# Pre-tiled weights for the cast copies, another buffer layout in the first batch of tiles, and a last norm in halves

## The edit

Four things change. The casts read weights that the host has laid out in the order of the bf16 copy, so that one piece is a run of whole rows (8 or 16 KB of float32 each) in place of many short ones. In the first batch the third v buffer (gv) moves to another region (the wad[5] region), and the vn tiles of three of the five tiles share one region (wad[7]); the later load of w_ada pieces into wst, which takes over those regions, then follows other tiles. x of tiles 2 and 3 is loaded after the four pieces of v's weights, where x of tile 2 stood after the second piece. The last group's final norm works by halves of 512 columns, its last three steps of the second matmul finish one tile ahead of the other, and one tile's additions go to VectorE.

```diff
             load_w(n)
-            if n in (1, 3, 4):
-                load_x({1: 2, 3: 3, 4: 4}[n])
+            if n == 3:
+                load_x(2)
+                load_x(3)
+            if n == 4:
+                load_x(4)
         for j in (2, 3, 0, 1):
...
             if kind == "q":
-                dst, c0, rr = wq_d[h][j][:, 2 * m:2 * m + 2, :], (0, 1024, 2048)[j] + h * 256, R("wq_d", h, j, m)
+                ps_ = slice(32 * m, 32 * m + 32)
+                dst, src, rr = wq_d[h][j][ps_].rearrange("p a b -> p (a b)"), w_qkv[h][j][ps_], R("wq_d", h, j, m)
             else:
-                dst, c0, rr = wg_d[h][:, 2 * m:2 * m + 2, j * 256:(j + 1) * 256], (3072, 6144)[j] + h * 256, R("wg_d", h, j, m)
-            DMA("pool", dst, w_in[m * 256:(m + 1) * 256, c0:c0 + 256].rearrange("(kc p) n -> p kc n", p=128), [], [rr], gs_, pace=after)
+                ps_ = slice(64 * j + 16 * m, 64 * j + 16 * m + 16)
+                dst, src, rr = wg_d[h][ps_].rearrange("p a b -> p (a b)"), w_og[h][ps_], R("wg_d", h, j, m)
+            DMA("pool", dst, src, [], [rr], gs_, pace=after)
             return True
...
         SCH.alias([("wad", 6)], [("gu", 2, 0), ("gu", 2, 1), ("gu", 3, 0), ("gu", 3, 1)])
-        SCH.alias([("wad", 7)], [("gv", 2, 0), ("gv", 2, 1), ("vn", 2), ("vn", 3)])
+        SCH.alias([("wad", 7)], [("vn", 2), ("vn", 3), ("vn", 4)])
         gu += [xbuf[0][:, 0, :], xbuf[0][:, 1, :], wad[5][:, 0:1024]]
-        gv.append(xbuf[1][:, 0, :])
-        vx = xbuf[1][:, 1, :].bitcast(BF16)
-        vn += [vx[:, 0:1024], vx[:, 1024:2048], wad[5][:, 1024:1536].bitcast(BF16)]
+        gv.append(wad[5][:, 1024:2048])
+        vx = wad[7].bitcast(BF16)
+        vn += [vx[:, j * 1024:(j + 1) * 1024] for j in range(3)]
         TB = 5
...
             y_out(i)
-        SCH.alias([("wad", kc) for kc in range(5)] + [("gu", 4, 0), ("gu", 4, 1), ("vn", 4)], [("hT", i) for i in range(8, 32)])
-        SCH.alias([("gu", 2, 0), ("gu", 2, 1), ("gu", 3, 0), ("gu", 3, 1), ("gv", 2, 0), ("gv", 2, 1), ("vn", 2), ("vn", 3)], [("wst",)])
+        SCH.alias([("wad", kc) for kc in range(5)] + [("gu", 4, 0), ("gu", 4, 1), ("gv", 2, 0), ("gv", 2, 1)], [("hT", i) for i in range(8, 32)])
+        SCH.alias([("gu", 2, 0), ("gu", 2, 1), ("gu", 3, 0), ("gu", 3, 1), ("vn", 2), ("vn", 3), ("vn", 4)], [("wst",)])
         load_const(1)
...
             for m in range(2):
-                casts.append((wo_d[j][:, 4 * m:4 * m + 4], w_out[m * 512:(m + 1) * 512, j * 512:(j + 1) * 512].rearrange("(kc p) n -> p kc n", p=128), R("wo_d", j, m)))
+                casts.append((wo_d[j][64 * m:64 * m + 64].rearrange("p a b -> p (a b)"), w_out[j][64 * m:64 * m + 64], R("wo_d", j, m)))
         for j in range(8):
             for m in range(2):
-                casts.append((w1_d[j][:, 4 * m:4 * m + 4], w1[m * 512:(m + 1) * 512, j * 512:(j + 1) * 512].rearrange("(kc p) n -> p kc n", p=128), R("w1_d", j, m)))
+                casts.append((w1_d[j][64 * m:64 * m + 64].rearrange("p a b -> p (a b)"), w1[j][64 * m:64 * m + 64], R("w1_d", j, m)))
             for m in range(2):
-                r0 = j * 512 + m * 256
-                casts.append((w2_d[j][:, 2 * m:2 * m + 2], w2[r0:r0 + 256, :].rearrange("(f p) n -> p f n", p=128), R("w2_d", j, m)))
+                casts.append((w2_d[j][64 * m:64 * m + 64].rearrange("p a b -> p (a b)"), w2[j][64 * m:64 * m + 64], R("w2_d", j, m)))
 
...
 
-        def ffn2(g, ft):
+        def ffn2(g, ft, ss_=(0, 1)):
             bk = ft % 4
-            for s_ in range(2):
+            for s_ in ss_:
                 for hh in range(2):
...
                 out_ops.append(DMA("sp", out[ts_, :], tf[s_], rt, [R("out", i)], ob_sem[s_]))
+
+        def final_last(g, s_):
+            kg = g % 2
+            i = 2 * g + s_
+            so = (i % 32) * 8
+            X = xg[kg][s_]
+            hv = [slice(hh * 512, (hh + 1) * 512) for hh in range(2)]
+            for hh, cs in enumerate(hv):
+                TT("dve", tf[s_][:, cs], banks[4 + 2 * s_ + hh][:, :], g2s[:, cs], ALU.mult, [PB(4 + 2 * s_ + hh), R("g2s")], [R("tf", s_, hh)])
+                TT("dve" if s_ else "pool", X[:, cs], tf[s_][:, cs], X[:, cs], ALU.add, [R("tf", s_, hh), R("xg", kg, s_)], [R("xl", s_, hh)])
+                ACTF(tf[s_][:, cs], X[:, cs], AF.Square, [R("xl", s_, hh)], [R("tf", s_, hh), R("s5", so, hh)],
+                     accum_out=sm4[:, so + 3 + hh:so + 4 + hh])
+            TS("dve", sm4[:, so + 6:so + 7], sm4[:, so + 3:so + 4], sm4[:, so + 4:so + 5], 1.0 / D, ALU.add, ALU.mult,
+               [R("s5", so, 0), R("s5", so, 1)], [R("v5", so)])
+            TS("dve", sm4[:, so + 6:so + 7], sm4[:, so + 6:so + 7], EPS, None, ALU.add, None, [R("v5", so)], [R("v5", so)])
+            RSTD(sm4[:, so + 6:so + 7], sm4[:, so + 5:so + 6], R("v5", so), R("r5", so))
+            for hh, cs in enumerate(hv):
+                STT(tf[s_][:, cs], X[:, cs], sm4[:, so + 5:so + 6], nfs[:, cs], ALU.mult, ALU.mult,
+                    [R("xl", s_, hh), R("r5", so), R("nfs")], [R("tf", s_, hh)])
+                out_ops.append(DMA("sp", out[i * 128:(i + 1) * 128, cs], tf[s_][:, cs], [R("tf", s_, hh)], [R("out", i, hh)], (ob_sem, mxi_sem)[hh][s_]))
 
...
                     ffn1(nx, ft - 30)
-                ffn2(g, ft)
+                if nx is not None or ft < 29:
+                    ffn2(g, ft)
+                elif ft == 31:
+                    for s_ in range(2):
+                        for f_ in (29, 30, 31):
+                            ffn2(g, f_, (s_,))
+                        final_last(g, s_)
                 if ft == 1 and n > 0:
                     fn()
-            evac(g)
-        final(order_g[-1])
+            if nx is not None:
+                evac(g)
         return finish(nc, SCH, esem, out_ops)
...
         "bsp": np.ascontiguousarray(np.asarray(b_s[0], f).T),
-        "w_out": np.ascontiguousarray(w_out[0], dtype=f),
-        "w1": np.ascontiguousarray(w1[0], dtype=f),
-        "w2": np.ascontiguousarray(w2[0], dtype=f),
+        "w_qkv": np.stack([np.stack([kp(w_in[0][:, c0 + h * 256:c0 + h * 256 + 256]) for c0 in (0, 1024, 2048)]) for h in range(4)]),
+        "w_og": np.stack([kp(np.concatenate([w_in[0][:, c0 + h * 256:c0 + h * 256 + 256] for c0 in (3072, 6144)], axis=1)) for h in range(4)]),
+        "w_out": np.stack([kp(w_out[0][:, j * 512:(j + 1) * 512]) for j in range(2)]),
+        "w1": np.stack([kp(w1[0][:, j * 512:(j + 1) * 512]) for j in range(8)]),
+        "w2": np.stack([kp(w2[0][j * 512:(j + 1) * 512]) for j in range(8)]),
         "nfgb": bc(normf_g),
```

More of the change, by code:

```diff
@@ L262, in build_program @@
     w_gt = din("w_gt", [128, 128])
+    w_qkv = din("w_qkv", [4, 3, 128, 2048])
+    w_og = din("w_og", [4, 128, 4096])
     bifb = din("bifb", [128, 512])
@@ L270, in build_program @@
     bsp = din("bsp", [128, 8])
-    w_out = din("w_out", [D, D])
-    w1 = din("w1", [D, 4 * D])
-    w2 = din("w2", [4 * D, D])
+    w_out = din("w_out", [2, 128, 4096])
+    w1 = din("w1", [8, 128, 4096])
+    w2 = din("w2", [8, 128, 4096])
     nfgb = din("nfgb", [128, D])
```

## What the kernel has to compute

```
mod = silu(c) @ w_ada + b_ada                   # shift, scale, gate for two sub-layers
h   = rmsnorm(x) * (1 + sc1) + sh1
z   = h @ w_in                                  # q, k, v, o, u, v_b, two merge gates, 16 gate columns
A   = bidirectional chunkwise mLSTM(conv(q), conv(k), v)     # 4 heads of 256, normed, * sigmoid(o)
B   = gelu(u) * (w_s mixed over 128 positions, layernorm(gelu(v_b)))
x   = x + g1 * ((sigmoid(gA) * A + sigmoid(gB) * B) @ w_out)
x   = x + g2 * (relu(modulate(rmsnorm(x)) @ w1)^2 @ w2)
out = rmsnorm(x)
```

## Baseline

| what | value |
|---|---|
| time, median of 3 runs | 2370.88 us (2370.76 to 2378.68) |
| profiled execution: its own time, span of its slowest core | 2383.2 us, 2381.6 us |
| TensorE busy | 2219.5 us (93%) |
| VectorE, ScalarE, GpSimd busy | 1403.2, 1129.8, 948.9 us |
| GpSimd's DMA queue (software_dynamic) | 36960 packets, 29.66 MB, 13.4% of 16 engines |

### Profiler output for the unedited kernel

How to read it: one execution, slowest core, us unless ns; L and a number is a source line. 1 busy time by engine, 2 the same in 40 slices (tenths; PEclk the granted TensorE clock), 3 DMA queues, 4 the chain that set the end, 5 groups by cost and what they waited for, 6 DMA issues and landing times.

```text
span 2381.6 us, 49251 instructions; the slowest of 8 cores (2346.8 to 2381.6 us)
## 1 busy us (share of the span) xinstructions
PE 2219.5 (93%) x15036; PEld 1339.7 (56%) x15036; DVE 1403.2 (59%) x3065; ACT 1129.8 (47%) x2274; POOL 948.9 (40%) x1154
## 2 busy tenths in 40 slices
PE   5989999979899999999867999999999999999997
PEld 1444545446566555555523566666666666666664
DVE  2757787768788878878758733343333334333432
ACT  4644554378676666666535533333333333333332
POOL 1646666112377666656646612212222222212221
PEclk7999999999999999999979999999999999999998
DMA  9645454225866755645666620111111111111000
GB/s 303 175 92 143 124 139 125 76 37 81 84 82 84 133 96 96 146 87 100 113 158 189 201 84 30 48 54 54 54 50 50 54 54 54 54 54 54 30 17 36
DMA packets 141937, 219.96 MB, mean 92 GB/s; under 512 B 15655, under 2 KB 96103, under 8 KB 136686
## 3 DMA queue, kind: packets, MB, share of 16 engines
q1 hardware_dynamic: 104718, 187.16, 25.2%
q0 software_dynamic: 36960, 29.66, 13.4%
HBM read 196.08 MB, written 79.71 MB: 116 GB/s over the span
## 4 chain that ended last, share of the span: by engine, by line
PE 75%; DVE 8%; DMA 7%; issue 6%; POOL 2%; ACT 1%; DVEq 0%; SPq 0%; POOLq 0%; ACTq 0%
PE ps L359 73%; DVE arena L399 5%; PE ps L371 2%; DMA hf_d<-arena 2%; POOL arena L394 1%; ACT arena L379 1%; DMA arena<-w_vum 1%; DVE arena L394 1%; DMA mixa_d<-arena 1%; DMA arena<-x 1%; DMA mix_d<-arena 1%; DMA arena<-wg_d 1%; DMA arena<-hf_d 1%; DMA w_d<-w 0%; DVE arena L391 0%
## 5 line engine op out<-in xcount | busy, mean ns | idle before, releaser
L359 PE MATMUL ps<-arena 128*128 128x512 bf16 (+7 forms) x14012 | 2176.9, 321 | 129.5 <-DVE arena L399 46.9
L359 PEld LDWEIGHTS ps<-arena 128*128 128x128 bf16 (+1 forms) x14012 | 1279.3, 98 | 986.7 <-issue 227.8
L394 POOL TENSOR_TENSOR arena<-arena 128x1 f32<-128x1 f32 (+3 forms) x648 | 697.5, 1084 | 1057.6 <-ACT arena L379 352.9
L399 DVE SCALAR_TENSOR_TENSOR arena<-ps,arena 128x256 bf16<-128x256 f32 (+6 forms) x1474 | 606.1, 414 | 635.0 <-ACT arena L379 489.4
L379 ACT ACTIVATE arena<-ps 128x256 f32<-128x256 f32 (+2 forms) x972 | 496.7, 524 | 848.5 <-PE ps L359 719.3
L379 ACT ACTIVATE arena<-arena 128x514 bf16<-128x514 f32 (+5 forms) x558 | 403.7, 733 | 266.0 <-DVE arena L399 98.3
L399 DVE SCALAR_TENSOR_TENSOR arena<-arena 128x256 bf16<-128x256 f32 (+3 forms) x257 | 271.6, 1057 | 63.8 <-POOL arena L394 24.4
L379 ACT ACTIVATE arena<-ps,arena 128x512 f32<-128x512 f32 (+3 forms) x512 | 252.9, 519 | 117.2 <-DVE arena L1049 31.6
L394 DVE TENSOR_TENSOR arena<-ps,arena 128x512 bf16<-128x512 f32 (+4 forms) x294 | 169.2, 583 | 104.4 <-PE ps L359 102.2
L391 POOL TENSOR_SCALAR arena<-arena 128x1 f32<-128x1 f32 (+2 forms) x317 | 152.1, 482 | 149.4 <-ACT arena L379 121.2
L399 DVE SCALAR_TENSOR_TENSOR arena<-arena,ps 128x514 f32<-128x514 f32 x240 | 178.7, 745 | 28.4 <-PE ps L359 25.0
(11 more groups left out here) (17 smaller groups left out, 86.8 us busy)
## 6 DMA issues: line engine op xcount, KB each, us to landing
arena<-x SPq DMA_DIRECT2D x64, 512.0 KB, 4.6
arena<-w_ada SPq DMA_DIRECT2D x8, 2048.0 KB, 10.2
hf_d<-arena SPq DMA_DIRECT2D x128, 128.0 KB, 4.1
arena<-hf_d SPq DMA_DIRECT2D x128, 128.0 KB, 3.3
w_d<-w POOLq DMA_DIRECT2D x32, 512.0 KB, 8.6
out<-arena SPq DMA_DIRECT2D x32, 512.0 KB, 3.2
arena<-w_d SPq DMA_DIRECT2D x13, 1024.0 KB, 5.9
arena<-w_vum SPq DMA_DIRECT2D x12, 1024.0 KB, 16.9
```

Source lines behind the costliest of these rows:

```text
L359: ins = e.matmul(o_, l_, r_, start=st, stop=sp)
L394: return E(eng, lambda e, o_=o_, a_=a_, b_=b_, op=op: e.tensor_tensor(o_, a_, b_, op), reads, writes, 0.6 if op == ALU.pow else vcost(eng, ...
L399: e.scalar_tensor_tensor(o_, a_, sc, b_, op0, op1), reads, writes, vcost("dve", o_))
```

## Expected

The prediction took the kernel as bound by TensorE, busy for 2219.5 of 2381.6 us. Its terms summed as 2370.9 - 15 - 4 - 1 - 5 = 2346 us, range 2327 to 2362.

## On the chip

The edit saved 0.81% of the run time.

The kernel became faster: the ratio to the time before is 0.9919, 95% interval 0.9895 to 0.9943, which on a median of 2371.3 us before is 2352.1 us, 19 us less. The profiled execution took 2355.5 us, with a span of 2353.9 us on its slowest core. Two of the four executions after ran with the four cores of one die at a granted clock of 0.83 to 0.87 and took 2600 and 2663 us; executions of this kind are left out of every time and ratio here, on both sides.

What follows compares the result with a forecast made beforehand.

Steps and rivals of the forecast that it cites:

- The middle stage, "15 us of the 100": Between 450 and 1420 us: of 100 us of TensorE idle time, shorter waits for small transfers win 15 us.
- The packet price, "a quarter of the share or less": Weight casts on GpSimd's queue: 120 ns a packet plus 0.035 ns a byte, so long rows cut their DMA share to a quarter.
- The first batch, 4 us: First tiles: the 2 MB w_ada load also waits for the third tile's store, easing TensorE's 7 us stop; 4 us won.
- The fear: First tiles: the w_ada load lets the next store pass, but the store after that may be caught behind it.
- x of two tiles behind the weights of v, 1 us: Start: with x of tiles 2 and 3 later, one 512 KB load leaves the path of the 27.05 us w_vum wait; 1 us.
- The norm by halves, 5 us: End: residual adds and what follows become halves on two engines; 16 us after the last matmul become about 10.5, 5 us won.
- The rival, that 8 KB packets would block small transfers for longer: Middle-stage waits for small stores double, some 35 us lost against 10 won, 2396 us; chance of slower 0.04.

## Afterwards

### Why the prediction came out right in sum, and where its terms were off

The prediction was 2346 us, 25 us less than before (15 in the middle stage, 4 in the first batch, 1 at the start, 5 at the end), within 2327 to 2362. The measured ratio of 0.9919 is 2352 us, 19 less. The main cause of the outcome is that small stores and loads hold up the first two stages less. In the profiles the first stage ended 7 us earlier (median of the cores 457.6 to 450.6 us), because TensorE's stop behind one late store, 3.4 to 6.6 us on five of the eight cores, went away. The middle stage became shorter and more even: in three kernels with short rows of the casts and otherwise the same middle stage (24 cores) its median was 878.6 us, the longest core of each 883 to 891; in three with long rows, the changed kernel among them, 875.1 us, longest 877 to 880. By the slowest core that is some 9 us (mean of the longest, 887.4 to 878.2), by the median 3.5. The long rows bring both, the moved load the first alone: with the long rows alone the first stage ended at 451.4 us and the middle stage took 873.9, with the buffers moved alone 452.9 and 877.5. For the first stage the runs show the cause; for the middle stage it is read from waits and spreads, as told below. The end of the program gave nothing. 7 + 9 + 0 = 16 us, inside the interval of the measured 19 (14 to 25 us). That the sum came so near is partly luck: three terms were too large and one too small.

The timed executions show the same without a trace. From the fastest core to the slowest it was 8 to 17 us in each of 12 executions with long rows for all casts (median 11), and 14 to 56 in each of 49 with short rows (median 25); in 16 of those the first batch was changed, and it was 14 to 48. With the long rows left out of the change the kernel took 2361.6 us in the median, with long rows for 80 of the 116 casts 2354.3 on the same chip.

**The middle stage, "15 us of the 100": mis-sized.** By the two profiles it is 13.5 us (median 889.1 to 875.6), but the profiled execution before was 12 us longer than the timed ones; set against other kernels with short rows it is 3.5 us for the median core and 9 us for the slowest. Part of that one execution's length was not waiting at all: TensorE's mean granted clock in its middle stage was 0.961 and TensorE was busy there for 801 us on the mean of the cores, where in the three other kernels with short rows the clock was 0.970 and the busy time 794 us. With long rows these were 0.971 and 792, and idle time came to 83 us a core in place of 85. Whether the waits brought the clock down is not shown. The waits for small transfers did not shrink evenly either. In four kernels with short rows, waits of engines for DMA in this stage came to 22 to 27 us a core on average, and up to 53 on one, the core with the longest middle stage (896.9 us); in three with long rows to 22 to 24 us, and no more than 28. What went is the bad luck of single cores. That is read from the traces of seven kernels, 56 cores; no run changed one store alone.

**The packet price, "a quarter of the share or less": wrong.** Two points, at 723 and 1356 B, were drawn out to 8 KB: 120 ns a packet and 0.035 ns a byte would be 430 ns for the 8.9 KB packets of the change. In 450 to 1420 us 2944 packets held 17.7% of 16 engines: 0.177 x 970 x 16 / 2944 = 933 ns each, 0.105 ns a byte. The share fell from 28.9% to 17.7%, by two fifths; over all eight cores from 25.6% to 17.4%, by a third. All these sizes are means of unlike packets, which the trace lists one by one. Before, they were of 512, 1024 and 2048 B, with medians of 60, 98 and 173 ns and means of 122, 126 and 222; after, of 8 and 32 KB (a sixteenth of a 128 or 512 KB piece), with medians of 1028 and 3082 ns; half of the packets after, and 1 in 20 before, carry only 4 B and took some 22 ns. So a short packet had no fixed price of 120 ns, and a byte of an 8 or 32 KB packet cost 0.09 to 0.13 ns, no less than the medians before (0.08 to 0.12). What was saved is about what the short packets took beyond their medians, most of it in those of 512 B: 1749 us of DMA engine time a core became 897 for the same bytes, while the rest went from 2195 to 1780. The median landing of the mixa_d stores fell from 3.8 to 2.5 us on the slowest core, from 3.2 to 2.5 over all cores.

**The first batch, 4 us: the mechanism was right, and so was the size by itself.** With only the buffers moved, so that the 2 MB load of w_ada follows the store, the first stage ended 4.7 us earlier, at 452.9 us. The fear that the store after that one would be caught behind the load came true there (it took 9.5 to 11.7 us to land), but TensorE did not stop for it; in the whole change stores landed in 7.2 us at most on any core. What the prediction did not see is that two parts of the change each cure the stop. With only the long rows the first stage ended at 451.4 us, with the load still ahead, because the store landed in 11.1 to 12.7 us, where it had taken 11.2 to 18.1 and TensorE had stopped for those of 15 us and more. Together they gave the 7 us.

**x of two tiles behind the weights of v, 1 us: nothing, and nothing was moved.** The scheduler had placed these loads by its own model, and their order on the queue is the same with the new source order; the first matmul of v starts at 60.5 us as before.

**The norm by halves, 5 us: the work shrank as foreseen, the end did not.** From the last matmul to VectorE's last instruction the time fell from 12.1 to 8.2 us. But the long rows made GpSimd's closing drain 10.3 us long, where it was 3.9, and that ended last. With the halves alone, 12.5 us passed from the last matmul to the end of the span; with the long rows alone 20.6; with both 15.9; with neither 15.8. So the long rows lose 4.8 us and the halves beside them gain 4.7. Alone the halves gain 3.3, not 5: VectorE's last instruction comes 3.9 us sooner, and from there to the end 4.3 us pass in place of 3.8. The step that failed is one that the prediction did not have: what closes the program once the last tile is stored. The Trainium skill, "VectorE: DVE Perf Modes", section "The DRAIN you can't avoid", tells apart a flush after each VectorE operation and a DRAIN of some 12 ns, constant on all five engines, in the runtime's code around a kernel. Beside that, the closing DRAIN here took 7 ns on SyncE, but 3.9 to 10.3 us on GpSimd; it stands at a line of the kernel, so it may be a third kind, and the measurement decides.

**The rival, that 8 KB packets would block small transfers for longer: not seen.** It asked for twice the waits and 2396 us. The packets became even longer, up to 32 KB and 3.1 us each, and yet the landings of the small stores became shorter, waits of engines for DMA in the middle stage went from 27 to 24 us a core, and the longest middle stage fell.

Still open: of the middle stage's gain, how much comes from the time that casts hold the DMA engines and how much from GpSimd's shorter issue. With half of the saved issue time given back by a memset behind each cast, the stage took 875.1 us, against 873.9 with the long rows alone. And why GpSimd's closing drain grew.

### What to carry to other kernels

Look at what the engines do after the last store, since a faster last stage may only uncover an engine's closing drain; a change far from the end (how weights are cast, over 1000 us earlier) moved it by 6.4 us. Where the time is that of the slowest of several cores, compare spreads as well as medians, and get the size of a stage from several kernels that share it, not from one profiled execution. In a kernel ordered by its own scheduler, compare the order of instructions before and after: a source line that moves may move nothing, and two parts of a change may remove the same wait. Before drawing a line through mean packet times, look at which sizes make up the means.

### What the runs showed of the hardware that was not expected

- GpSimd's closing drain took 3.9 us with 36960 packets of its cast queue, 7.2 us with 17760 and 10.3 us with 4000, for the same 29.66 MB, on all eight cores alike, although the last cast was issued some 1100 us earlier. The cause was not found.
- A byte of a cast cost about the same in long packets as in short ones at their median: a packet of 512 B held its DMA engine for 60 ns in the median, one of 2048 B for 173, of 8 KB for 1028, of 32 KB for 3082 (450 to 1420 us, all cores, before and after). The mean of the 512 B packets was 122 ns.
- A wait that the profile puts on TensorE's sequencer at the end of the program (5.0 us with the long rows alone) was a wait for GpSimd, whose drain ended 0.2 us before the span.
